# Taking the softmax reciprocal on a transposed denominator, before it is broadcast

### What does this kernel compute?

```python
def attend(qb):
    logits = jnp.einsum('bqhd,bkhd->bhqk', qb, k).astype(jnp.float32) * scale
    p = jax.nn.softmax(logits, axis=-1).astype(v.dtype)
    return jnp.einsum('bhqk,bkhd->bqhd', p, v)
...
attn = rms_norm(attn, attn_out_norm_g)
```

### Which lines change?

The row of denominators is turned into a 128x4 tile by four float32 matmuls with one moving column (`tailB1`). The reciprocal is taken there, and split into two bf16 parts (`tailB2`). Eight matmuls against the identity, with the column broadcast to 64 as weights, spread it over 64 partitions (`tailB3`), and the product reads it from PSUM. The steps at which the pieces are placed change too.

```diff
-                ps_d = ps3("ps_d", [64, 512])
+                ps_d = ps3("ps_d", [128, 512])
...
-                def tailA2(hh):
-                    o64 = osb[hh % 2][64:65, :]
-                    cp(V, dh[64:65, 0, :], o64, [b_osb[hh % 2]], [b_dh])
-                    cp(V, dtmp[64:65, :], dh[64:65, 0, :], [b_dh], [b_dh])
-                    tt(V, dh[64:65, 1, :], o64, dtmp[64:65, :], ALU.subtract, [b_osb[hh % 2], b_dh], [b_dh])
-
-                def tailB(hh):
-                    mm(ps_d[:], ones_b[64:65, 0:64], dh[64:65, 0, :], True, False, [b_const, b_dh], [b_psd])
-                    mm(ps_d[:], ones_b[64:65, 0:64], dh[64:65, 1, :], False, True, [b_const, b_dh], [b_psd])
+                def tailB1(hh):
+                    o = osb[hh % 2]
+                    for j in range(4):
+                        mm(ps_d[:, j:j + 1], o[64:65, j * 128:(j + 1) * 128], ones_f[64:65, 0:1], True, True,
+                           [b_osb[hh % 2], b_const], [b_psd])
+
+                def tailB2(hh):
+                    recip(rdT[:], ps_d[:, 0:4], [b_psd], [b_rd])
+                    cp(V, rd_hi[:], rdT[:], [b_rd], [b_rd])
+                    cp(V, rd_tmp[:], rd_hi[:], [b_rd], [b_rd])
+                    tt(V, rd_lo[:], rdT[:], rd_tmp[:], ALU.subtract, [b_rd], [b_rd])
+
+                def tailB3(hh):
+                    for j in range(4):
+                        o_ = ps_d[0:64, j * 128:(j + 1) * 128]
+                        mm(o_, rd_hi[:, j:j + 1].to_broadcast([128, 64]), ident_b[:], True, False, [b_rd, b_const], [b_psd])
+                        mm(o_, rd_lo[:, j:j + 1].to_broadcast([128, 64]), ident_b[:], False, True, [b_rd, b_const], [b_psd])
 
                 def tailC(hh):
                     h = hh % 8
-                    recip(rden[:], ps_d[:], [b_psd], [b_rden])
-                    tt(V, att[:, h, :], osb[hh % 2][0:64, :], rden[:], ALU.mult, [b_osb[hh % 2], b_rden], [b_att[h]])
+                    tt(V, att[:, h, :], osb[hh % 2][0:64, :], ps_d[0:64, :], ALU.mult, [b_osb[hh % 2], b_psd], [b_att[h]])
...
                             defer(step + 1, lambda hh=hh: tailA(hh))
-                            defer(step + 2, lambda hh=hh: tailA2(hh))
-                            defer(step + 7, lambda hh=hh: tailB(hh))
-                            defer(step + 10, lambda hh=hh: tailC(hh))
+                            defer(step + 4, lambda hh=hh: tailB1(hh))
+                            defer(step + 6, lambda hh=hh: tailB2(hh))
+                            defer(step + 8, lambda hh=hh: tailB3(hh))
+                            defer(step + 11, lambda hh=hh: tailC(hh))
                             if h == 7:
-                                defer(step + 22, lambda qc=qc: normA(qc))
-                                defer(step + 24, lambda qc=qc: normB(qc))
+                                defer(step + 18, lambda qc=qc: normA(qc))
+                                defer(step + 22, lambda qc=qc: normB(qc))
```

More of the change, by code:

```diff
@@ L536, in build_nc @@
                 b_modd = Buf("modd")
-                dh = sb3("dh", [65, 2, 512], BF16)
-                dtmp = sb3("dtmp", [65, 512])
-                b_dh = Buf("dh")
+                rdT = sb3("rdT", [128, 4])
+                rd_tmp = sb3("rd_tmp", [128, 4])
+                rd_hi = sb3("rd_hi", [128, 4], BF16)
+                rd_lo = sb3("rd_lo", [128, 4], BF16)
+                b_rd = Buf("rd")
                 sel65 = sb3("sel65", [65, 64])
```

### What did one profiled run look like?

How to read it: one execution, slowest core, us unless ns; L and a number is a source line. 1 busy time by engine, 2 the same in 40 slices (tenths; PEclk the granted TensorE clock), 3 DMA queues, 4 the chain that set the end, 5 groups by cost and what they waited for, 6 DMA issues and landing times.

```text
span 1529.9 us, 21809 instructions; the slowest of 8 cores (1522.2 to 1529.9 us)
## 1 busy us (share of the span) xinstructions
PE 1137.1 (74%) x6283; PEld 541.4 (35%) x6354; DVE 729.3 (48%) x1021; ACT 697.5 (46%) x1512; POOL 365.8 (24%) x496
## 2 busy tenths in 40 slices
PE   1534443898989894888657643279799999999998
PEld 0222222332323231444246521034344444444444
DVE  2355545486878773122235556535153254245235
ACT  4465534897979781222268844436301201211210
POOL 2132333110101013000113344300323422422421
PEclk9677766898999995899887965589899999999999
DMA  6211000000000005100210000063331131221105
GB/s 135 60 32 37 1 0 1 1 1 8 1 8 1 7 1 59 32 0 1 38 19 2 2 1 1 0 151 125 56 55 29 28 56 28 35 49 28 28 1 220
DMA packets 27155, 51.29 MB, mean 34 GB/s; under 512 B 3104, under 2 KB 14624, under 8 KB 27040
## 3 DMA queue, kind: packets, MB, share of 16 engines
q0 software_dynamic: 18608, 23.56, 10.5%
q1 hardware_dynamic: 8432, 26.33, 5.1%
HBM read 64.01 MB, written 8.39 MB: 47 GB/s over the span
## 4 chain that ended last, share of the span: by engine, by line
PE 61%; ACT 13%; DVE 10%; issue 8%; DMA 4%; POOL 3%; ACTq 0%; DVEq 0%; POOLq 0%; SPq 0%
PE p_psU L164 15%; PE p_psD L164 14%; PE p_ps_o L164 8%; PE p_ps_l L164 7%; PE p_psX L164 4%; ACT s_Et L179 4%; PE p_psA L164 3%; ACT s_scr L179 3%; PE p_psC L164 2%; DMA s_xt<-x 2%; PE p_psZ L164 2%; POOL s_yg L190 1%; DVE s_x L190 1%; PE p_ps_zz L164 1%; PE p_ps_d L164 1%
## 5 line engine op out<-in xcount | busy, mean ns | idle before, releaser
L190 DVE TENSOR_TENSOR s_x<-s_x,p_psD 128x512 f32<-128x512 f32 x256 | 175.7, 688 | 269.8 <-PE p_psD L164 268.4
L179 ACT ACTIVATE s_PT<-p_ps_l 128x512 bf16<-128x512 f32 x512 | 256.1, 658 | 31.3 <-PE p_ps_l L164 30.5
L179 ACT ACTIVATE s_rl<-p_psU 128x512 bf16<-128x512 f32 x128 | 76.4, 597 | 343.9 <-PE p_psU L164 327.6
L164 PE MATMUL p_psU<-s_hT,s_wup 128*128 128x512 bf16 x1004 | 223.1, 381 | 3.1 <-DVE s_hT L190 2.0
L164 PE MATMUL p_psD<-s_wdn,s_actT 128*128 128x512 bf16 x1003 | 221.2, 379 | 1.1
L164 PE MATMUL p_ps_l<-s_QT,s_KT 96*128 96x512 bf16 x512 | 199.4, 391 | 1.4 <-DVE s_QT L184 1.4
L164 PE MATMUL p_ps_o<-s_PT,s_Vt 128*65 128x512 bf16 x512 | 197.7, 386 | 1.9 <-ACT s_PT L179 1.6
L190 POOL TENSOR_TENSOR s_actT<-s_rl 128x512 bf16<-128x512 bf16 x128 | 132.9, 1039 | 120.9 <-ACT s_rl L179 118.1
L164 PEld LDWEIGHTS p_psU<-s_hT,s_wup 128*128 128x128 bf16 x1024 | 100.4, 98 | 124.4 <-issue 4.7
L164 PEld LDWEIGHTS p_psD<-s_wdn,s_actT 128*128 128x128 bf16 x1024 | 100.4, 98 | 120.7
L203 DVE RECIPROCAL s_rden<-p_ps_d 64x512 f32<-64x512 f32 x32 | 107.1, 3348 | 31.4 <-PE p_ps_d L164 30.1
(11 more groups left out here) (179 smaller groups left out, 1623.1 us busy)
## 6 DMA issues: line engine op xcount, KB each, us to landing
s_xt<-x SPq DMA_DIRECT2D x32, 512.0 KB, 3.8
s_wup<-w_up POOLq DMA_DIRECT2D x8, 1024.0 KB, 9.6
s_wdn<-w_dn POOLq DMA_DIRECT2D x8, 1024.0 KB, 8.5
out<-s_x SPq DMA_DIRECT2D x16, 512.0 KB, 2.7
s_wB<-w_in POOLq DMA_DIRECT2D x8, 256.0 KB, 11.0
s_wo<-w_out POOLq DMA_DIRECT2D x8, 256.0 KB, 10.2
s_mixA<-s_modd SPq DMA_DIRECT2D x4, 256.0 KB, 3.1
s_wB<-w_in POOLq DMA_DIRECT2D x8, 128.0 KB, 7.0
```

The costliest lines, as they stand in the source:

```text
L164: K.op(T, lambda: nc.tensor.matmul(out, lhsT=lhsT, rhs=rhs, start=start, stop=stop), rd, wr)
L179: K.op(A, lambda: nc.scalar.activation(out, in_, func, **kw), rd, wr)
L190: K.op(eng, lambda: e.tensor_tensor(out, in0, in1, op), rd, wr)
```

### How long did it take before?

| quantity | value |
|---|---|
| time, median of 3 runs | 1533.34 us |
| profiled execution, its own time | 1531.13 us |
| profiled execution, span of the slowest core | 1529.9 us |
| PE busy | 1137.1 us (74%) |
| DVE busy | 729.3 us (48%) |
| ACT busy | 697.5 us (46%) |
| reciprocal of the denominator, 64x512 | 32 times, 3348 ns each |

### Did it help?

Slower: a run takes 1.5% more time than it did.

The kernel after the change takes 1557.62 us (median), before 1533.27 us: +24.3 us; the ratio is 1.0153, 95% interval 1.0142 to 1.0165. The medians are of all executions and the ratio is of the fast ones alone, since in a few others the cores of one die, or both, had a lower granted clock and took several per cent longer. The profiled execution took 1556.33 us, its slowest core 1555.1 us.

A forecast was written before the change was run, and what follows sets the result against it. ScalarE's exponentials were taken to set the attention stage's pace, with TensorE overfilled by the change. Terms of +16 us (heads), -2 us (normalisation stall) and -4 us (stage end) summed to +10 us: 1542 us, 8 in 10 between 1526 and 1560.

The forecast's parts named there:

- The reciprocal on VectorE costs nothing in most heads: Attention stage: the 3.3 us reciprocal runs on VectorE beside ScalarE's exponentials, so it costs nothing in most heads.
- The blocks cost 1.7 us: TensorE, per head: eight 128-column matmuls at 0.11 us, 0.9 us, plus four float32 ones at 0.2 us, 0.8 us.
- TensorE has 1.2 us to spare, so each head is 0.5 us over: Attention heads: ScalarE 8.16 us, TensorE 6.9 us; new matmuls 1.7 us against 1.2 us of room; 32 heads, +16 us.
- The stall at the normalisation stays, -2 us: Heads after a normalisation pass: TensorE's wait for the denominator, 20.8 us in all, only moves; -2 us in all.
- The end of the stage, -4 us: End of the attention stage, nothing overlapping: denominator's cast to product falls from 6.9 us to about 3 us, -4 us.

### Why was the prediction wrong?

I forecast 1542 us (1526 to 1560), from a sum of +10 us. Measured were 1557.6 us, +24.3 us: the time lies in the range, the direction is right, and the change is almost two and a half times the sum that I had forecast.

**The main cause.** TensorE has more work per head than before, and more than ScalarE. Its own 32 matmuls, 0.218 us apart, take 6.97 us. The change takes 0.64 us off TensorE (two broadcast matmuls of 512 columns) and adds 1.06 us (four float32 matmuls of one column) and 0.66 us (eight of 128 columns): its work goes from 7.61 to 8.69 us. ScalarE, as long as it is fed, ends an exponential every 0.49 us, which makes 7.84 us for 16. So TensorE becomes the limit, and the head goes from 7.96 to 8.90 us. Six kernels show it, ordered by TensorE's work:

| kernel | TensorE's work per head, us | period measured, us |
|---|---|---|
| before | 6.97 + 0.64 = 7.61 | 7.96 |
| after, float32 block made bf16 | 6.97 + 0.27 + 0.65 = 7.89 | 8.04 to 8.11 |
| after, half of the broadcast matmuls | 6.97 + 1.07 + 0.43 = 8.47 | 8.68 |
| before, plus the unused float32 block | 6.97 + 0.64 + 1.06 = 8.67 | 8.88 to 8.98 |
| after | 6.97 + 1.06 + 0.66 = 8.69 | 8.90 |
| after, blocks spread over eight steps | 6.97 + 1.60 + 1.28 = 9.85 | 9.96 |

In all six the head is longer than the larger of the two sums, even in before, where the broadcast matmuls let ScalarE run dry for 0.12 us in each head.

Adding the float32 block alone to the old kernel, with nothing taken out, made the head 8.88 to 8.98 us and the time 1567.8 us; doing the block in bf16 in the new kernel gave back 0.8 us of the 0.94 us, and the stage was then 307.6 us, 3.1 us shorter than before.

**The reciprocal on VectorE costs nothing in most heads: right.** VectorE was relieved of 141.7 us, and no ordinary head became faster. In before the 3.3 us instruction ran beside the exponentials.

**The blocks cost 1.7 us: right.** It is 1.72 us, though each part was a little off: 0.27 us per float32 matmul, not 0.2 us, and 0.08 us per broadcast one, not 0.11 us. The Trainium skill, "TensorE: Matmul & The Clock Gate" (Part 1, "Wait — 56ns, not 53.3ns?"), gives 55.6 ns from start to start at 128 columns at the upper clock. The trace agrees: the eight start 0.05 to 0.06 us apart, only the second 0.08 us behind the first. That is 0.45 us, and the rest of the 0.66 us is the switch into and out of the block.

**TensorE has 1.2 us to spare, so each head is 0.5 us over: the step that failed.** I took 8.16 us for ScalarE's head from 15 exponentials in 7.65 us. That stretch holds the whole duration of one exponential (0.60 us) and a place at which ScalarE had run dry, so it overstates a step. Fifteen exponentials without such a place take 7.45 us, which is one of 0.59 us and 14 steps of 0.49 us; core 7 of before:

```profile
305.52 7.45 ACT L179 ACTIVATE s_PT<-p_ps_l 128x512 bf16<-128x512 f32 x15
```

ScalarE's own work is 7.84 us per head, and a head of before took 7.96 us. Even against that the room was 7.96 - 6.97 = 0.99 us, and 1.72 us is 0.73 us over. I also took it for granted that TensorE could use all its room. It can't: it may be ahead by four PSUM tiles at most, and in the steps ahead of the float32 block its logits matmuls start 0.49 us apart (302.54, 303.03, 303.52 us), ScalarE's pace, where it could do 0.437 us. About four such steps are the 0.21 us which the measured period has over the sum in the kernel after. This last part is read from the trace; more PSUM tiles weren't tried. Together it is 0.94 us per head: 25 ordinary heads gave +23 us, where I had put +16 us for all 32.

**The stall at the normalisation stays, -2 us: the mechanism was right, the size was not.** ScalarE's longest wait is 7.9 us in both kernels. The three pairs of heads at it became 1.5, 3.0 and 2.3 us longer (28.06 to 29.58, 27.69 to 30.72 and 27.45 to 29.73 us), +6.8 us in all; two heads' overrun of 0.94 us each makes 5.6 us of that, and 1.2 us is left, where I had -2 us. The granted clock of TensorE spreads the pairs. It falls to its lower level, 1.2 GHz, during each wait and stays there for a while when TensorE works again. On core 7 that was 5.6, 4.7 and 4.5 us in before and 4.1, 6.4 and 4.6 us in after. Stretches behind the second wait, first before, then after: start and end, length, busy us (count) of PE, PEld, DVE, ACT and POOL, then granted clock, DMA share and GB/s.

```profile
445.30:449.90 4.60, 4.60 (x11) 1.56 (x12) 3.40 (x2) 2.21 (x4) 0.00 (x0) 0.50 0.00 0
```

```profile
453.40:459.70 6.30, 6.30 (x21) 2.94 (x22) 0.68 (x1) 3.35 (x6) 1.03 (x1) 0.50 0.19 44
```

On core 0 of the kernel after the second stretch was 3.1 us in place of 6.4 us, and its pair of heads 29.10 us in place of 30.72 us, so a microsecond at the lower level cost about half a microsecond. The sum over the three is nearly the same in both kernels (14.8 and 15.1 us on core 7), so the clock doesn't explain the 1.2 us, whose cause stays open. Moving the normalisation two steps later, behind the small reciprocal, took 13.3 us off the time: the relief of VectorE could have paid for itself only here, and the change put the small reciprocal behind the multiplications.

**The end of the stage, -4 us: right.** It is 3.2 us shorter.

The sum as measured is +23.2 (the 25 ordinary heads and the edges of the row) + 6.8 - 3.2 = +26.8 us for the stage of core 7, against a forecast of +10 us; the time shows +24.3 us, since core 7, the slowest after, has 1.6 us less work elsewhere than the slowest core of before.

### What carries over to other kernels?

Where two engines run close together, 7.84 against 7.61 us per head here, take the pace of each where it doesn't wait, and add up what a change gives to each: a 3.3 us instruction off an engine with room bought nothing, and 1.08 us more per head on its neighbour cost 23 us over 25 heads. Compare the two not only by their sums: with a lead of four tiles neither could use all of its room. Put small matmuls into a dense stream in one block rather than singly, and in bf16 where precision lets it: four together cost 1.06 us in float32 and 0.27 us in bf16, four single ones 1.60 us. Look where an engine's queue holds a long piece ahead of a short one that another engine waits for: two steps of delay for the long one were worth 13 us.

### What did the runs show of the hardware?

- A matmul of one column in float32 is recorded as two pairs of weight load and matmul (256 for 128 of the program), in bf16 as one (128 for 128). The Trainium skill, "FP8 and Floating Point Precision" (TensorE Precision Notes), speaks of four passes for true FP32. The trace records two pairs, each with a weight load of 128 columns that takes 187 ns, against 91 ns for the one in bf16; how many passes a pair holds it doesn't show.
- A break in the stream of matmuls has a price apart from its work: the first inserted matmul starts 0.31 us behind the last ordinary one, where ordinary ones start 0.22 us apart, and one float32 matmul alone costs 0.40 us. The Trainium skill, "TensorE: Matmul & The Clock Gate" (Part 2, "Step-by-step: what each phase is for"), says that weight loads are pulled ahead of running matmuls where the two don't conflict. For the ordinary ones the trace agrees (a load begins 0.03 to 0.22 us ahead of its own matmul); for the first of each insertion it doesn't: its load begins at the same 304.10 us as its matmul. Why was not tried.
- The granted clock has a state between its two levels of 1.2 and 2.4 GHz: 0.81 of full speed, from about 450 us to the end of the stage, in the unchanged kernel on two cores and with the bf16 row on six. Stretches of core 7 of the latter run, columns as above for such stretches (the clock is the third figure from the end):

```profile
400.00:420.00 20.00, 20.00 (x107) 8.64 (x106) 6.05 (x16) 19.74 (x41) 3.10 (x3) 1.00 0.00 1
...
470.00:490.00 20.00, 20.00 (x94) 8.97 (x92) 5.49 (x15) 17.94 (x34) 2.49 (x3) 0.81 0.00 1
```

The heads then take 9.44 us in place of 8.1 us there, and 9.15 us in place of 7.96 us in the kernel before, so the stage grows by 14 to 19 us on those cores. The Trainium skill, "TensorE: Matmul & The Clock Gate" (Part 1, "Seeing it yourself"), describes a limit on peak current that takes a whole die to 13/16 of the clock, 0.8125. In the profiled executions of the kernel after, and of the four experiments other than these two, the steady heads ran at 1.00 on every core. What brings it on was not tried and stays open. It does blur comparisons: after with four broadcast matmuls fewer has a stage 20.7 us longer than before at full clock, and yet is only 0.34% slower than before by the times measured side by side.
